# Gaps of 32 and 64 bytes around the mixer operand u

## What was changed

It puts a gap of 8 words (32 bytes per partition) in front of `u_hi`, one of 16 words (64 bytes) between `u_lo` and the other mixer tiles, and makes a later gap 16 words longer, so that the tiles behind that one keep their places over the mixer's tiles. Modulo 128 bytes `u_hi` and `u_lo` move from 64 to 96, `bufB` to `bufA` and their rounded twins from 64 to 32. Of the experts' tiles `ring_high` moves from 64 to 96, and `ring_gain`, `hn`, `ring_out`, `xslot`, `y_hi`, `y_lo` and `sel` from 64 to 32. `ring` and `extra` stay. No instruction is added or taken away.

```diff
-GAP = 40
+OPERAND_GAP, MIXER_GAP = 8, 16
+GAP = 40 + MIXER_GAP
...
         moments = sb("moments", [P, 2, 6])
 
+        sb("operand_gap", [P, OPERAND_GAP])
         u_hi = sb("u_hi", [P, KC, T], F32R, mixer_mem)
         u_lo = sb("u_lo", [P, KC, T], F32R, mixer_mem)
+        sb("mixer_gap", [P, MIXER_GAP], F32, mixer_mem)
         MIXER = [("bufB", 0, KC * T), ("bufG", 0, KC * T), ("cpad", CONVW - 1, (KC + 1) * T), ("bufC", 0, KC * T),
                  ("bufD", 0, KC * T), ("gateB", 0, KC * T), ("gateA", 0, KC * T), ("bufA", RNNW, KC * (T + RNNW))]
```

## The program it belongs to

```python
def token_mixer(u, ...):                       # u = rms_norm(h): [1, 256, 1024]
    z = u @ w_in                               # 1024 x 6144
    u_rnn, u_gelu, c_val, c_gate, z_ga, z_gb = jnp.split(z, list(SPLITS), axis=-1)
    h = rg_lru(causal_depthwise_conv(u_rnn, rnn_conv_w, rnn_conv_b), ...)
    y_a = (h * jax.nn.gelu(u_gelu)) @ w_rnn_out
    c = c_val * jax.nn.sigmoid(c_gate)
    c = causal_depthwise_conv(c, conf_conv_w, conf_conv_b)      # 31 taps
    c = jax.nn.silu(layer_norm(c, conf_ln_g, conf_ln_b))
    y_b = c @ w_conf_out
    return (jax.nn.sigmoid(z_ga) * y_a + jax.nn.sigmoid(z_gb) * y_b) @ w_out

def reference(x, ...):
    h = x + token_mixer(rms_norm(x, g_mix), ...)
    h = h + hierarchical_moe(rms_norm(h, g_ffn), ...)   # 32 experts, group top-1, expert top-2,
    return rms_norm(h, g_final)                         # silu(t @ w_gate) * (t @ w_up) @ w_down
```

## The kernel as it stood

| | us |
|---|---|
| time (median of 3) | 442.37 |
| profiled execution, its own time | 446.04 |
| its span | 444.0 |
| TensorE busy | 421.1 (95%) |
| weight loads, beside the matmuls | 343.0 (77%) |
| VectorE busy | 231.0 (52%) |
| ScalarE busy | 201.4 (45%) |
| GpSimd busy | 150.9 (34%) |

### Profiler output for the unedited kernel

How to read it: one execution, slowest core, us unless ns; L and a number is a source line. 1 busy time by engine, 2 the same in 40 slices (tenths; PEclk the granted TensorE clock), 3 DMA queues, 4 the chain that set the end, 5 groups by cost and what they waited for, 6 DMA issues and landing times.

```text
span 444.0 us, 9284 instructions
## 1 busy us (share of the span) xinstructions
PE 421.1 (95%) x3666; PEld 343.0 (77%) x3666; DVE 231.0 (52%) x535; ACT 201.4 (45%) x344; POOL 150.9 (34%) x97
## 2 busy tenths in 40 slices
PE   8999999999999999999999899979879999999992
PEld 8899999998999989999898556724545576565751
DVE  2989999999999583886455321111102111211115
ACT  7774556748987668565143213120303033132123
POOL 4299988876989957005400000000000000000001
PEclk9999999999999999999999999997969999999997
DMA  8996778783465698778996999999999999999982
GB/s 295 289 287 203 277 277 277 278 277 121 109 204 199 199 332 291 273 279 300 402 365 261 385 423 419 421 416 413 421 421 422 419 416 421 422 418 421 415 324 96
DMA packets 58770, 143.03 MB, mean 322 GB/s; under 512 B 5044, under 2 KB 43964, under 8 KB 47976
## 3 DMA queue, kind: packets, MB, share of 16 engines
q1 hardware_dynamic: 58712, 142.44, 85.0%
q10 hardware_dynamic: 16, 0.00, 0.0%
HBM read 141.39 MB, written 1.05 MB: 321 GB/s over the span
## 4 chain that ended last, share of the span: by engine, by line
PE 78%; DMA 6%; DVE 4%; SPq 4%; ACT 3%; issue 1%; POOL 1%; POOLq 0%; ACTq 0%; DVEq 0%
PE ps L1785 14%; PE ps L1533 12%; PE ps L1535 12%; PE ps L1534 12%; PE ps L1746 8%; PE ps L1845 6%; DMA ring<-in_w_up 5%; PE ps L1662 3%; PE ps L1718 3%; PE ps L1484 2%; DMA ring<-in_w_in 2%; PE ps L1663 1%; ACT xslot L957 1%; POOL ring_r L710 1%; SPq L569 1%
## 5 line engine op out<-in xcount | busy, mean ns | idle before, releaser
L710 POOL TENSOR_TENSOR ring_r<-ring,ring_r 128x1024 fp32r<-128x1024 f32 x58 | 142.1, 2481 | 61.3 <-ACT ring_r L763 61.3
L1533 PE MATMUL ps<-u_hi,ring_r 128*128 128x256 f32 x368 | 103.1, 280 | 1.0 <-ACT bufC L851 0.5
L1535 PE MATMUL ps<-u_hi,ring_r 128*128 128x256 f32 x368 | 102.7, 279 | 0.0
L1534 PE MATMUL ps<-u_lo,ring_r 128*128 128x256 f32 x368 | 102.7, 279 | 0.0
L1128 DVE SCALAR_TENSOR_TENSOR ps<-cpad,par,ps 128x256 f32<-128x256 f32 x232 | 92.1, 482 | 1.1 <-ACT ps L796 1.1
L716 POOL TENSOR_TENSOR hres<-xslot,ring 128x512 f32<-128x512 f32 x1 | 1.3, 1266 | 223.5 <-ACT xslot L1016 223.5
L763 ACT ACTIVATE ring_r<-ring 128x2048 fp32r<-128x2048 f32 x34 | 65.2, 1918 | 13.8 <-DMA ring<-in_w_in 5.9
L1533 PEld LDWEIGHTS ps<-u_hi,ring_r 128*128 128x128 f32 x368 | 69.1, 188 | 1.9 <-ACT bufC L851 0.9
L1535 PEld LDWEIGHTS ps<-u_hi,ring_r 128*128 128x128 f32 x368 | 70.0, 190 | 0.0
L1534 PEld LDWEIGHTS ps<-u_lo,ring_r 128*128 128x128 f32 x368 | 69.1, 188 | 0.0
L1398 DVE SCALAR_TENSOR_TENSOR y_lo<-ps,wslot,y_hi 128x1024 fp32r<-128x1024 f32 x9 | 11.6, 1284 | 72.0 <-ACT y_hi L953 72.0
(11 more groups left out here) (291 smaller groups left out, 730.9 us busy)
## 6 DMA issues: line engine op xcount, KB each, us to landing
ring<-in_w_in SPq DMA_DIRECT2D x22, 1024.0 KB, 5.3
ring<-in_w_gate SPq DMA_DIRECT2D x16, 1024.0 KB, 12.7
ring_high<-in_w_gate SPq DMA_DIRECT2D x16, 1024.0 KB, 23.5
ring<-in_w_up SPq DMA_DIRECT2D x16, 1024.0 KB, 16.8
ring<-in_w_down SPq DMA_DIRECT2D x12, 1024.0 KB, 18.5
ring<-in_w_down SPq DMA_DIRECT2D x20, 512.0 KB, 13.5
extra<-in_w_up SPq DMA_DIRECT2D x8, 1024.0 KB, 25.7
ring<-in_w_rnn_out SPq DMA_DIRECT2D x4, 1024.0 KB, 5.4
```

What stands on the lines that cost most here:

```text
L710: gp.tensor_tensor(ring_r[:, MIX_SLOT + k % SEG, cols], ring[:, MIX_SLOT + k % SEG, cols], ring_r[:, HI_SLOT + k % SEG, cols].bitcast(F32) ...
L1533: pe.matmul(dst, w_hi(k), x_hi(k), start=(k == 0), stop=False)
L1534: pe.matmul(dst, w_hi(k), x_lo(k), start=False, stop=False)
L1535: last = pe.matmul(dst, w_lo(k), x_hi(k), start=False, stop=(k == KC - 1))
```

## A guess before measuring

It took TensorE to bound the kernel where the change acts, with only the access rate able to change. Of 5.2 us from faster products, four fifths kept gave 442.4 - 4 = 438.4 us, range 432.5 to 447.5.

## On the chip

The kernel now needs 1.0% more time.

The changed kernel takes 448.19 us (median of 4, 448.02 to 448.93) against 442.48 us for the kernel before, measured beside it; the ratio is 1.0104, with a 95% interval of 1.0077 to 1.0131. By the medians it is 5.7 us slower, and outside the predicted range. The ratio isn't the quotient of the two medians, which would be 1.0129; by the interval the loss is 3.4 to 5.8 us. The kernel before was timed in 30 executions over the whole study and spread more than the changed one: 441.87 to 448.37 us, with medians of 443.8 and 444.0 us (13 executions each) beside the experiments.

A forecast was written before the change was run, and what follows sets the result against it.

The forecast's parts named there:

- That start addresses decide the pace: Split products on TensorE: same instruction, same clock, 116.3 or 111.7 ns each; start addresses could decide how reads fall.
- the slow stretches take the fast pace: Likeliest case: 720 matmuls before the gates and some 400 behind gain 4.6 ns each, 5.2 us; faster by over 0.2% 0.48.
- The share kept behind the mixer: Behind the mixer DMA is full, but transfers start earlier as ring places free; four fifths counted as kept, 4 us.
- The strongest way to the other side: Off the 64-byte grid, 1,024-byte rows or DMA pieces take one step in 16 more: about 447 us; slower 0.30.
- Its second half: Extra steps for DMA pieces off the 64-byte grid, a tenth of that reaching the 195 us of full DMA.
- That DMA doesn't set the pace: Split-product stretches: DMA share goes 0.77, 0.59, 0.56, 0.90, but 30 to 40 us has 0.62 and 87 matmuls in 10 us.

## Review

### Why the prediction was wrong

It predicted 438.4 us, faster by 4 us, from the observation that the same products ran at two paces in the trace of before. The kernel took 448.2 us, where before took 442.5.

**The main cause.** TensorE bounds the first 235 us, and the pace of its products depends on where the moving operand (u, while the weights are held) begins. All offsets here are modulo 128 bytes. With u at 64 a product can follow the last one after 113.3 ns. With u at 96, where the change puts it, it takes 118.3 ns in every panel. That is 1,104 products by 5.0 ns, 5.5 us, and the measured loss is 5.7 us. So close a match is in part luck: the old layout ran some stretches at 117.8 ns, and against its medians over 13 executions, 443.8 and 444.0 us, the loss is 4.2 to 4.4 us. With u alone moved to 96 and all mixer operands behind it left at 64, the kernel took 448.1 us; with u left at 64 and the rest moved to 32, it took 443.6 us, no change against 443.8 beside it (ratio 1.0001, 0.9981 to 1.002). The first expert product started 4.4 us earlier in the second of these than in the first, and the span was 4.6 us shorter.

**That start addresses decide the pace: right.** The prediction expected the pace of the same product to hang on where its operand begins. The paces measured were 120.0 ns with u at 0, 116.7 ns with the later operands at 32, 113.3 or 117.8 at 64, and 118.3 at 96.

**The step that failed: "the slow stretches take the fast pace".** The prediction took the two paces on u as room that the new addresses would win. Nothing in the trace of before favoured 96. All mixer operands lay at 64 there, and the two paces were two states of that one address, which can change when TensorE starts again after a wait. In fact the fast pace was what the old address had and the new one has not. The predicted gain of 1,120 products by 4.6 ns, 5.2 us, had about the size of the loss with the wrong sign, and that is a coincidence: the gain was counted between the two paces of 64, the loss is between 113.3 ns at 64 and 118.3 at 96. The count was high too, as only some 1,000 of the 1,120 products ran at the slow pace in that trace (659 on u, 336 behind it).

**A wrong basis.** The profiled execution of before (446.04 us) was longer than the median (442.48) by 3.6 us. The slow pace from 24 to 101 us, some 650 products by 4.5 ns, is worth 2.9 us, and that of 336 products from 162 to 202 us another 1.5 us. The trace of before thus showed a worse case than the typical one, and the gain was counted from it as if the typical execution had those slow stretches. The gap between the profiled time and the median stood in the table and should have been explained first: it suggested that the typical execution, of which there is no trace, had less left to win.

**The share kept behind the mixer: too small.** The prediction let four fifths of the mixer's time reach the end. All of it did, in the direction that came: with u alone moved, against u left in place, the experts began 4.4 us later and the span was 4.6 us longer; after the change they began 1.25 us later than in the trace of before, and the span was 1.3 us longer.

**The strongest way to the other side: right in time, wrong in mechanism.** It gave 447 us from addresses off a 64-byte grid, each row of an operand and each piece of a transfer taking one step in 16 more. No run shows such steps, and u at 0, on that grid, took 450.4 us, longer than at 96. Its second half, slower DMA to the experts' tiles, is refuted by the two traces: from the first expert product to the end it was 209.4 us before and 209.4 after, and the transfers ran at nearly the same rate, 424 GB/s in the stretch from 250 us before and 423 after.

**That DMA doesn't set the pace: right.** After the change the pace of u's products was 171 per 20 us with a DMA share of 0.53 and with one of 0.84. The Trainium skill, "SBUF — State Buffer", section "SBUF: two separate sides", says that the ports of the engines and those of DMA can't contend with each other; this trace agrees.

**The pace against a page's figure.** The Trainium skill, "TensorE: Matmul & The Clock Gate", section "Back-to-back issue gap", has 262 cycles for 256 columns at 2.4 GHz as the gap of an isolated product, by which an estimate is 109 ns. The paces here, in a stream with weight loads, are 113.3 to 120.0 ns at a granted clock of 1.00, 4 to 10% above that, and the measurement decides. The layout accounts for the 6% between the fastest and the slowest.

**What stays open.** Why a start address sets the pace, and what draws one of the two paces at 64, is not known. That the offset modulo 128 is what counts is not shown either: 64 was tried at three addresses (before, and moved by 128 and 256 bytes), and all four traces of these kernels have the fast pace on u in at least one long stretch, but 0 and 96 were tried at one address each, and u at 32 not at all. With all tiles moved by 128 bytes, and so at the same offsets modulo 128 as before, four of the first five executions took 447.6 to 448.9 us and two traced ones 442.2 and 444.4; moved by 256 bytes, ten took 443.4 to 448.9. None of the long ones has a trace. The slow pace of 64 in all of u's panels would explain them (1,104 by 4.5 ns, 5.0 us). It would also fit that the spans of the 43 executions on record with u and the rest at 64 lie from 439.8 to 446.4 us, 6.6 us apart, where all 1,487 split products at one pace or the other would differ by 6.7 us. But that is argued, not shown. If it holds, the layout before was better than the changed one mostly by how often it drew the fast pace: 3 of its 30 executions took over 447 us, all three on another chip than the one where four of five moved by 128 bytes did, and all 8 with u at 96 took over 447.

### What to carry to other kernels

Where TensorE streams back to back, the start address of the moving operand can be worth a few per cent of the stream (6% in pace here, about 1% of the kernel). Measure several executions of each layout, as one trace is one draw. Measure a shift by a full 128 bytes as a control too, since here that moved the median of five executions to 447.6 us. Read the pace from the starts in the timeline, as the mean duration of a product (280 against 282 ns here) hides it. And before a stretch of the trace is called slow and winnable, compare the profiled execution's time with the median.

### What the runs showed of the hardware

- The distance between products of 128x128 on 128x256 fp32r changed with the moving operand's start address: modulo 128 bytes, 120.0 ns with u at 0, 116.7 with the later operands at 32, 113.3 or 117.8 at 64, 118.3 with u at 96, all at a granted clock of 1.00 and with the weights' tiles in one place. Only 64 was tried at more than one shift.
- At 64 the pace stayed constant for up to 77 us. In stretches of at least 5 us it changed only behind a wait of TensorE, in either direction; one short stretch, near 23 us before, changed without one.
- DMA at shares from 0.46 to 0.91 left the pace alone, and so did VectorE's load: after the change the pace was the same with VectorE busy for all of the 20 us (40 to 60) and for 17.4 of them (130 to 150).
- The experts' part took 209.4 us with its tiles as before (`ring_high`, `ring_gain` and the rest at 64) and as after the change (`ring_high` at 96, the rest at 32), and 209.1 to 210.1 us over the eight traces.
